# First expert slot: four token tiles gathered early, the last tile's rows added by one-hot products

**Trace summary.** The page is one execution under the profiler, slowest core; times in us unless marked ns, Lnnn a source line. Parts: engine busy times, 40 slices in busy tenths (PEclk is TensorE's granted clock), DMA queues, the critical chain, the costliest instruction groups (busy, mean ns, idle before and its releaser), DMA issues.

```text
span 1012.1 us, 13537 instructions
## 1 busy us (share of the span) xinstructions
PE 965.1 (95%) x4862; PEld 494.0 (49%) x4862; DVE 457.8 (45%) x1204; ACT 241.8 (24%) x485; POOL 191.4 (19%) x265
## 2 busy tenths in 40 slices
PE   7999999999998999999899999999999999999991
PEld 4444446556556444434544344555565564444440
DVE  1403235666446466551233122456663565555523
ACT  2111346542001011111131124556210011111110
POOL 2333201331101111111124031023220011111100
PEclk8999999999999999999999999999999999999996
DMA  9716003242611979998652150135252059799946
GB/s 337 262 35 259 1 1 130 84 168 61 252 42 64 378 258 360 421 421 320 248 186 80 37 224 1 49 124 166 63 210 105 22 211 374 273 379 411 411 156 228
DMA packets 39769, 197.59 MB, mean 195 GB/s; under 512 B 7632, under 2 KB 7760, under 8 KB 23824
## 3 DMA queue, kind: packets, MB, share of 16 engines
q1 hardware_dynamic: 19744, 136.09, 34.3%
q0 software_dynamic: 15888, 45.87, 13.1%
q10 hardware_dynamic: 4064, 14.68, 3.9%
HBM read 177.22 MB, written 29.88 MB: 205 GB/s over the span
## 4 chain that ended last, share of the span: by engine, by line
PE 87%; DVE 5%; issue 3%; DMA 2%; ACT 1%; POOL 1%; POOLq 1%; SPq 0%; ACTq 0%; DVEq 0%
PE ps L676 78%; PE ps L674 7%; PE ps L692 2%; DMA cat<-y_rows 1%; DMA y_rows<-hn,isca 1%; DMA ring<-in_w 1%; DVE cat L1774 1%; POOLq L525 0%; DVE hT L1410 0%; ACT hn L1325 0%; DVE x L1921 0%; DVE tmp L1496 0%; POOL st L520 0%; DVE tmp L1546 0%; DVE hT L1915 0%
## 5 line engine op out<-in xcount | busy, mean ns | idle before, releaser
L676 PE MATMUL ps<-ring,hT 128*128 128x512 f32 (+2 forms) x1056 | 385.4, 597 | 6.4 <-DMA ring<-in_w 3.6
L676 PEld LDWEIGHTS ps<-ring,hT 128*128 128x128 f32 (+2 forms) x1056 | 149.8, 168 | 201.9 <-issue 200.3
L676 PE MATMUL ps<-ring,cat 128*128 128x512 f32 (+2 forms) x560 | 195.3, 596 | 2.4 <-ACT hn L1325 2.4
L676 PEld LDWEIGHTS ps<-ring,cat 128*128 128x128 f32 (+2 forms) x560 | 72.9, 162 | 81.7 <-issue 78.8
L620 POOL DMA_INDIRECT y_rows<-hn,isca x28 | 28.9, 1031 | 249.4 <-ACT hn L1325 217.6
L676 PE MATMUL ps<-hT,ring 128*128 128x512 f32 (+1 forms) x256 | 71.8, 437 | 0.9 <-DVE tmp L1496 0.7
L518 POOL TENSOR_SCALAR st<-st 128x1 f32<-128x1 f32 (+3 forms) x60 | 15.9, 265 | 279.6 <-ACT sqj L1163 104.7
L520 POOL TENSOR_TENSOR st<-st,half 128x1 f32<-128x1 f32 (+3 forms) x60 | 63.0, 1050 | 11.6 <-POOL st L518 11.4
L1431 DVE TENSOR_REDUCE st<-sqj 128x8 f32<-128x512 f32 x20 | 13.5, 682 | 111.7 <-ACT sqj L1178 111.6
L1915 DVE TENSOR_TENSOR hT<-ps,par 128x512 f32<-128x512 f32 x56 | 36.0, 685 | 55.7 <-PE ps L674 55.3
L1325 ACT COPY hn<-ps 128x1024 f32<-128x1024 f32 x28 | 28.4, 1013 | 118.3 <-PE ps L676 118.3
(11 more groups left out here) (258 smaller groups left out, 1216.4 us busy)
## 6 DMA issues: line engine op xcount, KB each, us to landing
ring<-in_w SPq DMA_DIRECT2D x82, 1024.0 KB, 9.4
kc<-in_w SPq DMA_DIRECT2D x12, 1024.0 KB, 11.3
vc<-in_w SPq DMA_DIRECT2D x10, 1024.0 KB, 11.6
v<-in_w SPq DMA_DIRECT2D x10, 1024.0 KB, 12.6
kva<-in_w SPq DMA_DIRECT2D x10, 1024.0 KB, 10.3
kc<-in_ck POOLq DMA_DIRECT2D x32, 256.0 KB, 3.6
vc<-in_cv POOLq DMA_DIRECT2D x32, 256.0 KB, 3.3
h_rows<-qk ACTq DMA_DIRECT2D x10, 512.0 KB, 2.6
```

The lines of the kernel that those rows point to most:

```text
L676: ins = pe.matmul(out, lhsT, rhs, start=start, stop=stop, skip_group_check=loose)
```

**Starting point.**

| | before |
|---|---|
| median of 3 runs | 1014.04 us |
| the profiled execution's own time | 1013.85 us |
| its span | 1012.1 us |
| PE busy (TensorE matmuls) | 965.1 us, 95% |
| DVE busy (VectorE) | 457.8 us, 45% |
| ACT busy (ScalarE) | 241.8 us, 24% |
| POOL busy (GpSimd) | 191.4 us, 19% |
| mean granted TensorE clock | 0.985 |
| chain that ended last | PE 87%, DVE 5%, issue 3%, DMA 2% |

**Computes.**

```python
def reference(x_prompt, x_sample, cache_k, cache_v, page_table, ...):
    for l in range(DEPTH):                       # DEPTH = 2
        u, va, q, k, vb = in_proj(xp, norm1_g[l], w_in[l], a_vnorm_g[l], qn_g[l], kn_g[l])
        s_a = chunk_mix_prompt(va, ws_m, a_bs[l])
        o_b = attn_prompt(q, k, vb, lam)
        xp = xp + merge_out(u, s_a, o_b, b_onorm_g[l], lam_init, w_out[l])
        xp = xp + hier_moe(xp, norm2_g[l], router_g[l], router_e[l], w_gate[l], w_up[l], w_down[l])
        ...   # the same for the 64 sample rows, which attend to a paged cache as well

def hier_moe(x, g2, r_g, r_e, w_gate, w_up, w_down):
    h = rmsnorm(x, g2).reshape(b * t, d)
    pg = jax.nn.softmax((h @ r_g).astype(jnp.float32), axis=-1)
    gi = jnp.argmax(pg, axis=-1)                 # one of 4 groups
    gw = jnp.max(pg, axis=-1)
    le = (h @ r_e).astype(jnp.float32).reshape(-1, N_GROUPS, E_PER)
    le_sel = jnp.take_along_axis(le, gi[:, None, None], axis=1)[:, 0]
    tw, ti = lax.top_k(jax.nn.softmax(le_sel, axis=-1), TOP_K)     # two of its 4 experts
    tw = tw / jnp.sum(tw, axis=-1, keepdims=True)
    ...
    hg = jnp.einsum('nd,edf->nef', h, w_gate)
    hu = jnp.einsum('nd,edf->nef', h, w_up)
    a = jax.nn.silu(hg) * hu * gates.astype(h.dtype)[..., None]
    return jnp.einsum('nef,efd->nd', a, w_down).reshape(b, t, d)
```

**Modification.** The four tiles' row numbers for slot 0 are found and gathered while the last output block runs, into a buffer of zeros. Products with the identity turn the gathered rows into the two banks, and products of tile 3's rows with tile 3's one-hot for expert 0 add the rows that were missing. To let the early rows be one range of HBM, tile 4 is stored ahead of tile 3 (`PLACE`), and all loads and row numbers follow. The indices of slots 0, 1 and 2 are moved around slot 0's products, and part of what `chosen` did becomes `lower_of`.

```diff
...
+PLACE = (0, 1, 2, 4, 3)
...
                   v[:, 0:TP, :].rearrange("p t n -> p (t n)"), kva[:, 0:TP, :].rearrange("p t n -> p (t n)")]
+        first_rows = ws[:, :, :].rearrange("p h t -> p (h t)")
...
+                wait(*full[MIX_IN[TP]].at("mix", TP))
+                nc.gpsimd.memset(first_rows, 0.0).then_inc(*pool_c.inc("zero"))
+
+                def gather_first():
+
+                    wait(*h_stored.at("h", TP))
+                    wait(*dve_s.at("first_in"))
+                    wait(*pool_c.at("zero"))
+                    pool.indirect_dma_start(first_rows, None, h_rows[0:TP * P, :], bass.IndirectOffsetOnAxis(ifirst[:, 0:1], 0),
+                                            bounds_check=TP * P - 1, oob_is_err=False).then_inc(*hs_in[0].inc("hs", "m", 0, by=16))
+
                 for t in SEQ:
+                    if t == SEQ[-1]:
+                        gather_first()
                     wait(*act_s.at("ss2", t))
                     rsqrt(stat["rs"][:, t:t + 1], stat["ss"][:, t:t + 1], 1, D, ("rs2", t))
 
...
 
-                wait(*h_stored.at("h", SEQ[-1]))
+                wait(*h_last.at("h"))
                 def gather_main(m):
                     wait(*dve_s.at("rows", min(g for g, es in enumerate(GROUPS) if m in es)))
                     gather(m % 2, igat[:, m:m + 1], ("m", m), hs_in[m % 2])
 
-                for m in range(3):
+                for m in range(1, 3):
                     gather_main(m)
                 for n in range(NSLOT):
 
...
 
+                def first_index():
+
+                    pe.wait_ge(*dve_s.at("first_hot"))
+                    claim("I")
+                    for t in SEQ[:-1]:
+                        mm(bank("I")[:, 0:4], onehot[:, 0, t, :], rows_of[:, t, 0, :], start=(t == SEQ[0]), stop=(t == TP),
+                           inc=full["I"].inc("first") if t == TP else None)
+
+                def first_turn(hf):
+
+                    pe.wait_ge(*hs_in[0].at("hs", "m", 0))
+                    claim(f"T{hf}")
+                    for j in range(HALF):
+                        k = hf * HALF + j
+                        mm(bank(f"T{hf}")[:, j * P:(j + 1) * P], first_rows[:, k * P:(k + 1) * P], ident, start=(j == 0), stop=False, loose=True)
+
+                def first_late():
+
+                    pe.wait_ge(*dve_s.at("late_hot"))
+                    pe.wait_ge(*act_s.at("hn2"))
+                    for hf in range(2):
+                        for j in range(HALF):
+                            k = hf * HALF + j
+                            mm(bank(f"T{hf}")[:, j * P:(j + 1) * P], hn2[:, TP - 1, k * P:(k + 1) * P], first_hot, start=False, stop=(j == HALF - 1), loose=True,
+                               inc=full[f"T{hf}"].inc("tr", "m", 0, hf) if j == HALF - 1 else None)
+                    pending.append((hs_used[0], ("tr", "m", 0)))
+
                 def after_second(n, k):
...
                     if (n, k) == (1, 3):
                         pe.wait_ge(*read["S0"].at("y", 0, TP - 1))
                         turn_half("x", TP - 1, 0)
+                        token_ranks(range(NT - 1))
                     if (n, k) == (1, 5):
-                        token_ranks(range(NT - 1))
+                        first_index()
                     if (n, k) == (1, KD - 2):
                         logits(TP - 1, (0,))
 
...
                 logits(TP - 1, (1,))
-                keep_busy(6)
+                keep_busy(2)
+                first_turn(0)
+                keep_busy(1)
                 token_ranks(range(NT - 1, NT + 1))
-                keep_busy(4)
+                first_turn(1)
+                first_late()
 
                 def index_rows(g):
 
@@ -1098,23 +1146,21 @@
                     while pending:
                         mm(bank("T0")[:, 0:P], ident, ident, tr=True)
 
-                index_rows(0)
-                keep_busy(4)
                 index_rows(1)
-                keep_busy(4)
-                index_rows(2)
-                keep_busy(12)
-                turn_in(0, ("m", 0), hs_in[0].at("hs", "m", 0))
                 for n in range(NSLOT + 1):
                     b = n % 2
                     if n < NSLOT:
                         up(b, ("m", n), 0, weights(n, 0))
                         free(len(FREED[n, 0]))
+                    if n == 0:
+                        index_rows(2)
                     if n >= 1:
                         turn_act(1 - b, ("m", n - 1))
                     if n < NSLOT:
                         up(b, ("m", n), 1, weights(n, 1))
                         free(len(FREED[n, 1]))
+                    if n == 0:
+                        index_rows(0)
                     if n in INDEX_AT:
                         index_rows(INDEX_AT[n])
                     if n + 1 < NSLOT:
...
                     act.wait_ge(*dve_s.at("hn2", t))
-                act.dma_start(h_rows[t * P:(t + 1) * P, :], hn2[:, t, :]).then_inc(*h_stored.inc("h", t, by=16))
+                arrival = h_last.inc("h", by=16) if scaled else h_stored.inc("h", t, by=16)
+                act.dma_start(h_rows[PLACE[t] * P:(PLACE[t] + 1) * P, :], hn2[:, t, :]).then_inc(*arrival)
 
...
                         exp_table()
 
                 for m, t in enumerate(SEQ):
+                    if t == SEQ[-1]:
+                        store_rows(TP)
                     for n in range(2 if t < TP else 1):
                         act.wait_ge(*read["F" if t < EARLY else f"S{n}" if t < TP else SAMPLE_OUT].at("y", n, t))
                     square("ss2", t, first=(m == 0))
-                    if m:
+                    if m and t != SEQ[-1]:
                         store_rows(SEQ[m - 1])
...
                         link(ins)
                         ins = vec.memset(M[NROW:P, mine], 0.0)
                     ins.then_inc(*dve_s.inc("M", t))
                     dve.wait_ge(*dve_s.at("M", t))
+
+                def lower_of(t):
+
+                    mine = slice(t * E, (t + 1) * E)
+                    one, other = groups(selA[:, mine], G, EG), groups(win[:, mine], G, EG)
                     link(vec.tensor_copy(selA[:, mine], M[:, mine]))
 
...
+                lower_of(2)
                 scaled(TP)
                 add_out(0, TP - 1)
                 chosen(TP)
-                turned(TP - 1, (0,))
+                lower_of(TP)
                 dve.wait_ge(*full["I"].at("ranks", NT - 2))
                 places((slice(0, (TP - 1) * E), slice(TP * E, NT * E)), NT - 2)
-                def early_hot(m):
+                def early_hot(m, label=None):
                     hot(m, slice(0, TP - 1))
-                    hot(m, slice(TP, NT))
-
+                    hot(m, slice(TP, NT), label)
+
+                early_hot(0, "first")
+                turned(TP - 1, (0,))
+                dve.wait_ge(*full["I"].at("first"))
+                vec.tensor_reduce(work[:, 0:1], bank("I")[:, 0:3], AX.X, ALU.add).then_inc(*read["I"].inc("first"))
+                dve.wait_ge(*read["I"].at("first"))
+                vec.tensor_scalar(ifirst[:, 0:1], work[:, 0:1], SKIP, None, ALU.add).then_inc(*dve_s.inc("first_in"))
                 add_out(1, TP - 1)
-                early_hot(0)
                 turned(TP - 1, (1,))
                 early_hot(1)
                 chosen(TP - 1)
                 dve.wait_ge(*full["I"].at("ranks", NT))
-                vec.tensor_copy(stat["cnt"], bank("I")[:, NT * E:(NT + 1) * E])
-                places((slice((TP - 1) * E, TP * E),), NT)
+                mine = slice((TP - 1) * E, TP * E)
+                link(vec.scalar_tensor_tensor(R[:, mine], bank("I")[:, mine], 1.0, M[:, mine], ALU.add, ALU.mult))
+                vec.tensor_tensor(first_hot, place[:, TP - 1, 0:1].to_broadcast([P, P]), iota[:, 0:P], ALU.is_equal).then_inc(*dve_s.inc("late_hot"))
+                vec.tensor_copy(stat["cnt"], bank("I")[:, NT * E:(NT + 1) * E]).then_inc(*read["I"].inc("ranks", NT))
+                lower_of(TP - 1)
 
                 def one_hot(s, at, places, first=0):
 
...
                     link(vec.tensor_tensor(past, r3, across(cap, NT, E), ALU.subtract))
                     link(vec.scalar_tensor_tensor(win, work, 0.5, win, ALU.is_gt, ALU.mult))
 
-                def in_turned(b, key):
-                    for hf in range(2):
+                def in_turned(b, key, halves=(0, 1)):
+                    for hf in halves:
                         dve.wait_ge(*full[f"T{hf}"].at("tr", *key, hf))
                         g = par[:, PAR["g2"]][:, hf * HALF:(hf + 1) * HALF].unsqueeze(2).to_broadcast([P, HALF, P])
                         vec.tensor_tensor(hsT[:, b, hf * HALF:(hf + 1) * HALF, :], bank(f"T{hf}").rearrange("p (j t) -> p j t", j=HALF),
@@ -1928,13 +1992,16 @@
                     dve.wait_ge(*act_s.at("sil", *key))
                     vec.tensor_tensor(act_sb[:, b, :], sil[:, b, :], bank(f"S{b}")[:, DE:2 * DE], ALU.mult).then_inc(*read[f"S{b}"].inc("gu", *key))
 
-                for g in range(STILL):
```

(32 more changed lines are left out.)

**Outcome.** Change in run time: +0.51%.

The median went from 1014.11 to 1020.68 us (six runs each); the ratio is 1.0051, 95% interval 1.0038 to 1.0065. The forecast was 1014.6 us, no change, with a range to 1018.5. The profiled execution took 1020.95 us.

A forecast was written before the change was run, and what follows sets the result against it. The prediction took TensorE to bound the kernel (95% busy). Slot 0's 5.8 us gain would not reach slot 1, held by VectorE, leaving about zero per layer: 1014.6 us, range 1011 to 1018.5.

The forecast's parts named there:

- Slot 0 comes earlier: Hand-over from the output product to the first expert slot: slot 0 starts at an estimated 321.4, some 5.8 us earlier.
- The late products: Products left behind the last tile's ranks, ahead of slot 0: sixteen for the last tile, about 1.9 us.
- the sum: Hand-over through slot 1's start: slot 0's gain does not reach slot 1, so about zero in each layer.
- The gain is given back on VectorE: Behind slot 0: index and logits 2.42 us, sort 3.25 us; VectorE reaches slot 1's rows at 334.8, as before.
- the strongest way to slower: Gap ahead of slot 1: clock falls, about 3 us at half rate, 1.6 us per layer; slower overall had chance 0.34.
- a row that it misread: Clock row of the kernel before: 13.2 us holding 5.2 us of idleness stayed at 1.00.

**Why the prediction was wrong.**

The main cause of the 6.6 us: the change puts VectorE's index step for slot 0 behind slot 0's products on TensorE, and with it the logits step and the sort by size, which stand later in VectorE's order. Slot 1 then waits 5.5 us for VectorE in each layer, and TensorE's clock falls in that wait. With VectorE's logits step and sort moved ahead of that index step, the kernel took 1008.0 us, 0.63% less than before, where the change as made takes 0.51% more. With the index products of slots 2 and 0 put back ahead of slot 0's products, it took 1015.54 us, level with before (ratio 1.0009).

- **Slot 0 comes earlier, but not by 5.8 us in both layers.** The forecast had it 5.8 us earlier through the gather off the path. It was 16.05 - 12.44 = 3.6 us in layer 1 and 16.08 - 10.86 = 5.2 us in layer 2. The late products were priced at full clock, and the products that turn the gathered rows, which stand among them on TensorE, were not in the sum; in layer 1 the granted clock was 0.50 from 314 to 320, and the two groups of eight turning passes took 1.92 and 2.05 us where they take 1.06 and 1.14 at full clock. With filling products in the two short waits ahead of them the clock stayed at 1.00, and slot 0 was 6.4 us earlier than before in both layers.
- **The gain is given back on VectorE: right.** The forecast added index and logits, 2.42 us, and the sort, 3.25 us, behind slot 0's last index products, and put slot 1 some 14.1 us behind slot 0. It was 13.83 us, against 8.38 before. Gains of 3.6 and 5.2 us and a loss of 5.45 us leave 1.8 us more than before in layer 1 and 0.2 us more in layer 2, where the sum said zero.
- **The clock in the new wait: the step that failed.** The sum took slot 1 at full rate and named a fall of the clock, 1.6 us per layer, only as the strongest way to slower. It fell in both layers: slot 1's first eight passes took 6.04 and 5.37 us instead of 3.67, and the stretch behind slot 1's start grew by 2.13 and 1.45 us. With twenty filling products in the wait and nothing else changed, the clock stayed at 1.00 and the passes took 3.67 us. That kernel took 1015.71 us, ratio 1.0006; besides these 3.6 us its trace gained 2.8 us ahead of slot 0, which the filling does not explain. The forecast's price for the fall was near, and its place was wrong: it stood outside the sum. (Twice 1.6 us on the forecast of 1014.6 us is 1017.8; it named 1017.5.)

Against a fall the forecast set a row that it misread: a stretch of 13.2 us in the kernel before held 5.2 us of idleness at a granted clock of 1.00. Its timeline shows that this was never one wait (timeline of PE, kernel before, between the layers):

```profile
498.00 6.94 PE L692 MATMUL ps<-c 128*128 128x128 f32 x60 [2.15 <-issue]
506.61 1.09 PE L674 MATMUL ps<-c,x 128*128 128x128 f32 x8 [1.67 <-DVE x L1921]
509.28 5.39 PE L676 MATMUL ps<-ring,hT 128*128 128x512 f32 x12 [1.59 <-DVE hT L1410]
```

Sixty filling and eight turning passes split it into waits of 2.15, 1.67 and 1.59 us. A sum of idle time over a stretch was set against a single wait of 5.5 us with nothing in it. Nor was that stretch safe: in the changed kernel the same filling passes stand behind a wait that is only a little longer (timeline of PE, changed kernel).

```profile
500.85 8.56 PE L709 MATMUL ps<-c 128*128 128x128 f32 x60 [2.34 <-issue]
```

They took 8.56 us instead of 6.94, with a granted clock of 0.61 over 500.85 to 503.

In the changed kernel's hand-over to slot 1, the granted clock was 0.68 over 333 to 336, in the wait, and 0.50 over 336 to 339, behind it. The Trainium skill, in "TensorE: Matmul & The Clock Gate", section "HAM oscillation — how this bites in real kernels", tells of products that come in bursts, whose clock falls in the wait between so that each burst starts at half rate. The trace agrees: slot 1's first eight passes, 6.04 us instead of 3.67, are such a burst.

The range, to 1018.5 us, was missed by two terms together. The 3.6 us of clock in slot 1 on the forecast of 1014.6 us make 1018.2, inside it; the 1.8 and 0.2 us left over ahead of slot 1 take the sum to 1020.2. The range did not allow for half clock in front of slot 0 as well, where slot 0 of layer 1 came 1.6 us later behind the last output product than slot 0 of layer 2.

**What to carry to other kernels.**

When a step of one engine is hung behind a later event of another engine, the steps that stand behind it in its program move too: here an index step of 0.6 us took 4.9 us of logits and sort with it. Follow the program on to the next thing that the bottleneck waits for, and put steps whose inputs are ready into the engine's own waits. Price a new wait of TensorE with the slower products behind it, by a row with one wait of that length, not by the idle share of a stretch; and where the wait can't be removed, try filling products, which kept the clock at 1.00 here in both layers.

**What the runs showed that was not expected.**

- The clock fell behind short waits too. With the index products of slots 2 and 0 put back ahead of slot 0's, waits of 1.96 and 1.02 us with a few tiny products between them were followed by passes partly at half rate (5.38 us for eight, 5.21 us in layer 2, instead of 3.67), and in the changed kernel two waits of 0.78 us ahead of the last logits were followed by a granted clock of 0.50; with the waits filled, so that 0.34 us of each was left, it stayed at 1.00.
- The length of a wait did not decide it. Between the layers, the sixty filling passes took 6.94 us behind waits of 2.15, 2.30 and 2.37 us (the kernel before, the one with the index products put back, the one with the sort moved ahead), and 8.56 us behind waits of 2.34 us (the change as made) and 2.08 us (the one with filling products in front).
- The same instructions meet the fall in one layer and not in the other. With the wait ahead of slot 1 filled and the same two waits of 0.78 us in front of slot 0, eight turning passes took 1.91 us in layer 1 and 1.06 us in layer 2. There the start of slot 0 differed by 1.2 us between the layers, so a saving of that size in such a place can't be read from one layer.
